# Norms between two products cut into two halves of the tokens, with their roots in PSUM, and sixteen steps of w_out dealt among the steps of the recurrent mixer

## The edit

At each of the four seams from a mixer to its network, from a network to the next mixer and from the last network to the second block, a function `seam` on each engine replaces the last group of the old product, the two norms and the first group of the new product. It works on two halves of 256 tokens. Products of the last group are cut to 256 columns; the two last blocks are done for the first half, then for the second half, with the ones products of the first half's norms among them; then the first group of the next product follows for the first half, with the ones products of the second half among it, and for the second half. The root of each norm stays in its PSUM bank, where the vector engine reads it, and squares of `x` go round three buffers and are summed by TensorE alone. The low part of one block a seam is made by the vector engine instead of GpSimd. In the mixer, four times four steps of `w_out` are placed among the later steps, ahead of the eight that were there. The diff, cut to its core:

```diff
@@ -148,6 +149,7 @@
         else:
             follow = [b for gemv in gemv_blocks("mod2", A["w_mod_2"][0], 0, 6) for b in (gemv, None)]
         follow = deque(follow)
+        follow.extendleft([None] * 2)
         for step in MLP_ORDER:
             q = int(step[-1])
             if step[:2] == "up":
@@ -201,11 +203,15 @@
     norms(2, 2, 3)
     norms(1, 4, 5)
     add("head", 1, 4)
+    order.append(("out", 4))
     add("head", 3, 0)
+    order.append(("out", 4))
     add("head", 1, 5)
     norms(0, 6, 7)
     add("head", 2, 3)
+    order.append(("out", 4))
     add("head", 3, 1, 2)
+    order.append(("out", 4))
     norms(2, 4, 5)
     norms(1, 6, 7)
     add("head", 2, 4, 5)
...
@@ -414,6 +420,8 @@
                 n_split += 1
         split_keys = [key for key, _, is_split in plan if is_split]
 
+        split_by_vector = [(key, 0, 1) for key in (*(f"up0_{l}" for l in range(DEPTH)), "glu10", "q2")]
...
         def x_at(c, n):
-            return (x_even, x_odd)[n % 2].at(n) if c == "in" else x_new.at(c, n)
+            return (x_even, x_odd)[n % 2].at(n) if c == "in" else x_new.at(c, n, 1)
+
+        def square_place(n):
+            return (ssum, sq_ring[1], sq_ring[0])[n % 3]
+
+        def half_of(bank, s):
+
+            if s is None:
+                return banks.of[bank][:, :], full.at(*bank)
+            n = bank[-1]
+            pair = (*bank[:-1], n - n % 2, s)
+            return banks.of[pair][:, HALF[n % 2]], full.at(*pair)
 
         order = mixer_order()
 
...
+            def finish_half(c, s):
+
+                bank = ("sum_square", c)
+                ps = banks.of[bank] if s else banks.take(bank, (res_prod, (c, DT - 1, 1)))
+                if s:
+                    pe.wait_ge(*res_prod.at(c, DT - 1, 0))
+                pe.wait_ge(*sq_added.at(c, "post", DT - 2, s))
+                pe.e.matmul(ps[:, HALF[s]], ones[:, :], ssum[:, HALF[s]], start=True, stop=False)
+                pe.wait_ge(*squared.at(c, "post", DT - 1, s))
+                pe.e.matmul(ps[:, HALF[s]], ones[:, :], sq_ring[1][:, HALF[s]], start=False, stop=True).then_inc(
+                    full.mark(*bank, s), 1)
+                if s:
+                    banks.release(bank)
+
+            def square_half(c, n, s):
+
+                bank = ("mean_square", c)
+                ps = banks.take(bank, (h_tmp, (c, DT - 1, 1))) if (n, s) == (1, 0) else banks.of[bank]
+                if s:
+                    pe.wait_ge(*h_tmp.at(c, DT - 1, 0))
+                for i in (n - 1, n):
+                    pe.wait_ge(*squared.at(c, i, s))
+                    m = pe.e.matmul(ps[:, HALF[s]], ones[:, :], square_place(i)[:, HALF[s]], start=i == 0, stop=i == DT - 1)
+                    m.then_inc(full.mark(*bank, s) if i == DT - 1 else sq_read.mark(c, i, s), 1)
+                if (n, s) == (DT - 1, 1):
+                    banks.release(bank)
+
+            def seam(c, last, c2, first, beside=None):
+
+
+                key, kt, rhs, bank, drained = last
+                n_kh = kt // 4
+
+                def half(ps, blk, m, k, operand, s, start, stop):
+                    hi, lo, ready = operand
+                    pe.wait_ge(*ready)
+                    return three(ps, slot_of[blk], 512 * k + P * m, hi[:, HALF[s]], lo[:, HALF[s]], start, stop)
+
+                def take_pairs(s):
+                    return [banks.take((*bank(n), s), drained(n + 1, s)) for n in (4, 6)]
+
+                pair = [take_pairs(0), take_pairs(1) if n_kh > 2 else None]
+                for kh in range(n_kh - 2):
+                    blk = (key, 1, kh)
+                    feed.drop(blk)
+                    block_ready(blk)
+                    for m in range(4):
+                        for s in range(2):
+                            for k in range(4):
+                                mm = half(pair[s][m // 2][:, HALF[m % 2]], blk, m, k, rhs(4 * kh + k), s,
+                                          kh == 0 and k == 0 and m % 2 == 0, False)
+                    read_by[blk] = block_read, blk
+                    mm.then_inc(block_read.mark(*blk), 1)
+                beside_b = {(0, 1): [(finish_half, c, 0)], (1, 0): [(square_half, c2, 1, 0)],
+                            (1, 1): [(square_half, c2, 3, 0)],
+                            (1, 2): [(square_half, c2, 5, 0), (square_half, c2, 7, 0)]}
+                for j in range(2):
+                    kh = n_kh - 2 + j
+                    blk = (key, 1, kh)
+                    feed.drop(blk)
+                    for two in range(2):
+                        block_ready(blk, [two])
+                        for m in range(4):
+                            for k in (2 * two, 2 * two + 1):
+                                mm = half(pair[0][m // 2][:, HALF[m % 2]], blk, m, k, rhs(4 * kh + k), 0,
+                                          kh == 0 and k == 0 and m % 2 == 0, j == 1 and k == 3)
+                            if j and two and m % 2:
+                                mm.then_inc(banks.close((*bank(4 + m - 1), 0)), 1)
+                if pair[1] is None:
+                    pair[1] = take_pairs(1)
+                for j in range(2):
+                    kh = n_kh - 2 + j
+                    blk = (key, 1, kh)
+                    for m in range(4):
+                        for do, *which in beside_b.get((j, m), ()):
+                            do(*which)
+                        for k in range(4):
+                            mm = half(pair[1][m // 2][:, HALF[m % 2]], blk, m, k, rhs(4 * kh + k), 1,
+                                      kh == 0 and k == 0 and m % 2 == 0, j == 1 and k == 3)
+                        if j and m % 2:
+                            mm.then_inc(banks.close((*bank(4 + m - 1), 1)), 1)
+                    if j == 0:
+                        read_by[blk] = block_read, blk
+                        mm.then_inc(block_read.mark(*blk), 1)
+                    else:
+                        read_by[blk] = full, (*bank(6), 1)
+
+                key, rhs, bank, drained = first
+                ps = [banks.take(bank(m), drained(m)) for m in range(4)]
+                beside_a = {(0, 2, 0): (finish_half, c, 1), (1, 1, 0): (square_half, c2, 1, 1),
+                            (1, 2, 0): (square_half, c2, 3, 1), (1, 3, 0): (square_half, c2, 5, 1),
+                            (1, 3, 2): (square_half, c2, 7, 1)}
+                for j in range(2):
+                    blk = (key, 0, j)
+                    feed.drop(blk)
+                    for k in range(4):
+                        block_ready(blk, [k // 2])
+                        for m in range(4):
+                            if (j, k, m) in beside_a:
+                                do, *which = beside_a[j, k, m]
+                                do(*which)
+                            half(ps[m][:, HALF[0]], blk, m, k, rhs(4 * j + k, 0), 0, j == 0 and k == 0,
+                                 j == 1 and k == 3)
+                blk = (key, 0, 0)
+                for k in range(4):
+                    for m in range(4):
+                        mm = half(ps[m][:, HALF[1]], blk, m, k, rhs(k, 1), 1, k == 0, False)
+                read_by[blk] = block_read, blk
+                mm.then_inc(block_read.mark(*blk), 1)
+                blk = (key, 0, 1)
+                for m in range(4):
+                    if m and beside:
+                        beside(m - 1)
+                    for k in range(4):
+                        mm = half(ps[m][:, HALF[1]], blk, m, k, rhs(4 + k, 1), 1, False, k == 3)
+                    mm.then_inc(banks.close(bank(m)), 1)
+                read_by[blk] = full, bank(3)
+                feed.ahead()
+                if beside:
...
@@ -807,23 +965,31 @@
                             next(steps)
                 for _ in steps:
                     pass
-                for _ in w_out(1):
-                    pass
-                finish_square(c)
                 c = f"mlp{l}"
-                mean_square(c)
                 h = h_tile(c)
+                seam(f"mix{l}", (f"w_out{l}", 2 * DT, mixed, lambda n: ("w_out", l, n),
+                                 lambda n, s: (y_copied, (f"mix{l}", n, s))),
...
-                                 lambda n: (y_copied, (c, n)) if q == 0 else (y_added, (c, q, n)))
-                finish_square(c)
+                            gemm(f"{step}_{l}", g, DT, f_tile(q), lambda n: ("down", l, q, n),
+                                 lambda n: (y_copied, (c, n, 1)) if q == 0 else (y_added, (c, q, n, 1)))
+                last = (f"down3_{l}", DT, f_tile(3), lambda n: ("down", l, 3, n),
+                        lambda n, s: (y_added, (c, 3, n, s)))
+                if l < DEPTH - 1:
+                    seam(c, last, f"mix{l + 1}", (f"glu{l + 1}0", h_tile(f"mix{l + 1}"), glu_bank(l + 1, 0),
+                                                  glu_drained(l + 1, 0)))
+                else:
+                    seam(c, last, "second", ("q2", h_tile("second"), lambda n: ("q2", n),
```

(184 more changed lines are left out.)

228 lines of the change are left out of this document (111 added, 117 removed).

## The program it belongs to

```python
def rms_norm(x, g):
    xf = x.astype(jnp.float32)
    y = xf * lax.rsqrt(jnp.mean(xf * xf, axis=-1, keepdims=True) + EPS)
    return (y * g.astype(jnp.float32)).astype(x.dtype)

def mixer(h, ...):
    u = h @ w_in.astype(h.dtype)
    ...
    return jnp.concatenate([h_m, a], axis=-1) @ w_out.astype(h.dtype)

def first_block(x, c, ...):
    ...
    for l in range(DEPTH):
        ...
        h = rms_norm(x, g_pre_mix[l]) * (1 + sc_mix) + sh_mix
        y = mixer(h, ...)
        x = x + gt_mix * rms_norm(y, g_post_mix[l])

        h = rms_norm(x, g_pre_mlp[l]) * (1 + sc_mlp) + sh_mlp
        f = jnp.square(jax.nn.relu(h @ w_ff1[l])) @ w_ff2[l]
        x = x + gt_mlp * rms_norm(f, g_post_mlp[l])
    return x

def second_block(x, ...):
    ...
        h = _rmsnorm(x, pre_g[i]) * (1.0 + sc[:, None, :]) + sh[:, None, :]
        ...
        x = x + gt[:, None, :] * _rmsnorm(y, post_g[i])
    return x
```

## Where the time went without the edit

| what | value |
|---|---|
| median of 3 runs | 2648.16 us (2647.52 to 2648.18) |
| profiled execution, its own time | 2647.85 us |
| span of the profile | 2646.5 us, granted clock 0.949 |
| PE busy | 2416.2 us, 91% |
| DVE, ACT, POOL busy | 1000.4, 1009.6, 1116.5 us |
| chain that ended last | PE 77%, DVE 10%, ACT 7%, POOL 2% |

### Profiler output for the unedited kernel

How to read it: one execution, slowest core, us unless ns; L and a number is a source line. 1 busy time by engine, 2 the same in 40 slices (tenths; PEclk the granted TensorE clock), 3 DMA queues, 4 the chain that set the end, 5 groups by cost and what they waited for, 6 DMA issues and landing times.

```text
span 2646.5 us, 28684 instructions
## 1 busy us (share of the span) xinstructions
PE 2416.2 (91%) x11181; PEld 1848.8 (70%) x11181; DVE 1000.4 (38%) x1872; ACT 1009.6 (38%) x1651; POOL 1116.5 (42%) x616
## 2 busy tenths in 40 slices
PE   5999889799999989987989999996999898999997
PEld 2777647577777758764756777784788666888886
DVE  1678852231112169985213111214221582203322
ACT  2335564333323232556434332324222573322323
POOL 1347724333334534773443343353442322444443
PEclk7999989899999989998989999997999998999998
DMA  6544301244553323220133443332222111343331
GB/s 215 193 159 151 104 1 58 85 159 159 168 177 133 96 96 93 84 64 17 48 96 103 136 131 119 116 96 88 64 67 63 45 25 46 98 128 96 95 96 48
DMA packets 166678, 265.72 MB, mean 100 GB/s; under 512 B 28304, under 2 KB 52368, under 8 KB 166544
## 3 DMA queue, kind: packets, MB, share of 16 engines
q1 hardware_dynamic: 158192, 249.54, 29.6%
q10 hardware_dynamic: 8352, 14.35, 1.6%
HBM read 255.46 MB, written 8.39 MB: 100 GB/s over the span
## 4 chain that ended last, share of the span: by engine, by line
PE 77%; DVE 10%; ACT 7%; POOL 2%; issue 2%; DMA 1%; SPq 0%; DVEq 0%; ACTq 0%
PE bank L571 23%; PE bank L573 22%; PE bank L572 22%; DVE bank L1751 3%; DVE acc L1777 2%; PE bank L541 2%; DVE y L1656 1%; POOL w_lo L2122 1%; PE bank L860 1%; POOL conv_acc L2168 1%; DVE x_all L1650 1%; PE bank L846 1%; PE bank L553 1%; PE bank L836 1%; DMA w_raw<-in_w_ada 1%
## 5 line engine op out<-in xcount | busy, mean ns | idle before, releaser
L2122 POOL TENSOR_TENSOR w_lo<-w_raw,w_hi 128x1024 fp32r<-128x1024 f32 x344 | 815.4, 2392 | 1065.2 <-ACT w_hi L1043 1064.6
L571 PE MATMUL bank<-h_hi,w_lo 128*128 128x512 f32 x1728 | 697.7, 404 | 52.7 <-POOL w_lo L2122 24.4
L573 PE MATMUL bank<-h_hi,w_hi 128*128 128x512 f32 x1728 | 679.5, 393 | 0.0
L572 PE MATMUL bank<-h_lo,w_hi 128*128 128x512 f32 x1728 | 679.3, 393 | 0.0
L1043 ACT ACTIVATE w_hi<-w_raw 128x1024 fp32r<-128x1024 f32 x344 | 341.7, 1041 | 840.6 <-PE bank L573 811.3
L571 PEld LDWEIGHTS bank<-h_hi,w_lo 128*128 128x128 f32 x1728 | 328.0, 190 | 178.1 <-issue 101.4
L573 PEld LDWEIGHTS bank<-h_hi,w_hi 128*128 128x128 f32 x1728 | 328.1, 190 | 70.9
L572 PEld LDWEIGHTS bank<-h_lo,w_hi 128*128 128x128 f32 x1728 | 329.0, 190 | 66.4 <-issue 3.1
L1751 DVE SCALAR_TENSOR_TENSOR bank<-a_pad,params,bank 128x512 f32<-128x512 f32 x406 | 276.0, 754 | 1.9
L571 PE MATMUL bank<-f_hi,w_lo 128*128 128x512 f32 x512 | 203.9, 398 | 7.7 <-DVE columns L1596 7.7
L573 PE MATMUL bank<-f_hi,w_hi 128*128 128x512 f32 x512 | 201.1, 393 | 0.0
(11 more groups left out here) (287 smaller groups left out, 3223.7 us busy)
## 6 DMA issues: line engine op xcount, KB each, us to landing
w_raw<-in_w_ff SPq DMA_DIRECT2D x128, 512.0 KB, 4.3
w_raw<-in_w_in SPq DMA_DIRECT2D x112, 512.0 KB, 3.7
w_raw<-in_w_ada SPq DMA_DIRECT2D x96, 512.0 KB, 4.8
w_raw<-in_w_in SPq DMA_DIRECT2D x64, 256.0 KB, 3.1
w_raw<-in_w_out SPq DMA_DIRECT2D x32, 512.0 KB, 3.8
w_raw<-in_w_mod SPq DMA_DIRECT2D x24, 512.0 KB, 5.7
x_spill<-x_all ACTq DMA_DIRECT2D x3, 2048.0 KB, 10.3
x_old<-x_spill ACTq DMA_DIRECT2D x2, 2048.0 KB, 9.1
```

Of the source, the lines that this page charges most:

```text
L571: pe.e.matmul(ps, w_lo[t][:, c0:c0 + P], hi, start=first, stop=False, skip_group_check=True)
L572: pe.e.matmul(ps, w_hi[t][:, c0:c0 + P], lo, start=False, stop=False, skip_group_check=True)
L573: return pe.e.matmul(ps, w_hi[t][:, c0:c0 + P], hi, start=False, stop=last, skip_group_check=True)
L2122: pool.e.tensor_tensor(w_lo[t][:, place], raw[s][:, 0:size], w_hi[t][:, place].bitcast(F32), ALU.subtract).then_inc(raw_free[s], 1)
```

## A guess before measuring

The prediction took TensorE to bound the kernel where the change acts, standing still at four seams. It summed 2648 - 56 for the seams - 8 for the mixer steps = 2584 us, range 2556 to 2618.

## On the chip

Change in run time: -0.84%.

The changed kernel takes 2626.57 us as the median of four runs (2619.21 to 2627.60), against 2647.84 us before. The ratio is 0.9916 with a 95% interval of 0.9897 to 0.9935: faster by about 21 us. The prediction of 2584 us had the direction right and missed the size; the time lies above its range.

What follows compares the result with a forecast made beforehand.

Steps and rivals of the forecast that it cites:

- The seams, forecast at -56 us: At the four seams between products, cutting each into two halves of 256 tokens was to save 14 us each, 56 in all.
- The mechanism: At each seam, TensorE has products of one half of the tokens while the other half's chain runs on other engines.
- The cost of an old seam: At each old seam, 27.8 us without a product plus some 3 us of slow start: about 31 us, four of them 124.
- The cost of the new seam: At each halved seam, 3 us for cutting products, 7 of ones products and about 7 of stall were to remain.
- the halving: In the seams, 960 products cut into two of 256 columns were to gain about 12 us in all, 3 a seam.
- The idle time and the ones products: At each new seam, a stall of about 7 us with the new blocks' weights, and twenty short ones products, about 7 us.
- A rival forecast: In the seams, ones products' stops lower the clock; 960 short products at half speed add 112 us, near 2696; slower 0.09.
- the same 14 us: Net saving forecast for each of the four seams: 31 - 3 - 7 - 7 = 14 us.
- The dealt steps, forecast at -8 us: In the recurrent mixer, sixteen steps of 0.68 us fall partly into TensorE's gaps, saving 4 us a layer, 8 in all.

## Afterwards

### Why the size was wrong

The kernel became 21 us faster because the halved seams keep TensorE in products: with them alone it took 2612.96 us against 2646.51, 33.6 us less. The sixteen steps of `w_out` that were dealt among the steps of the mixer took about 13 us of that away. A seam is here the stretch from the last column group of one part's product to the end of the first group of the next part's.

**The seams, forecast at -56 us, gave about -34.** The mechanism was the forecast one: at the first seam TensorE had stood without a product from 501.50 to 529.34 us, and now the next product follows 0.54 us after the last. This is the main cause of the measured gain. What was mis-sized is what stays behind.

- The cost of an old seam was put at 31 us. At the first seam the trace of the kernel before has 15.6 us idle, 11.8 us of ones products (matmuls with a matrix of ones, which sum the squares for a norm) and about 3 us of products slowed by the clock: 30.7 us, as forecast. The seam from the first network to the second mixer had 29.5 us: 73.2 us from 899.58 to 972.75, less 43.7 for its 192 products.
- The cost of the new seam was put at 17 us: 3 for the halving, 7 of ones products and 7 of stall. At the first seam it is 20: 5.4 us idle up to its last product, 7.7 us of ones products, and 7.1 us for the halving. The idle time and the ones products were right within 2 us. The halving was forecast from products at full clock, and 576 of them at 0.119 us do make 68.5 us against 65.5 for 288 whole ones at 0.2275, 3 us more. But they took 72.6, 4.1 us above that. Of this, 1.5 us is what eight products lose at full clock, each the first behind a block of ones products: the next product starts 0.31 us later instead of 0.12. Another 1.3 us is the clock. TensorE waited 2.64 us for the squares of the second half; over 528 to 533 us the granted clock was 0.66, a mean of both levels of 1.2 and 2.4 GHz, and the eleven products from 529.66 to 532.30 took 2.6 us instead of 1.3. The rest is spread thinly over the others.
- A rival forecast, in which half of the 1,920 short products run at half speed and cost 112 us, came true only for those eleven of 576 products in the first seam.
- The sum gave every seam the same 14 us. By the starts of the same events in both traces, the first gave 9.9 and the one after the first network 8.4. The last gave only 4.7, for a reason that the forecast did not look for: GpSimd builds the rotation matrix of the second block where its program reaches that block, and in the new order that is behind 4.64 us of work on the next weights. TensorE's first rope product waited 5.54 us. With the dealt steps left out the kernel took 2612.96 us, and with the matrix also built at the start 2607.40 us, 5.6 us less; the intervals of the two overlap, but the wait fell to 1.25 us.

**The dealt steps, forecast at -8 us, cost about 13.** This step failed in its sign. The forecast saw TensorE busy for only 61.87 of 80 us in the mixer and took the rest for room that other products can fill. The traces have the two mixers 7.7 and 5.2 us longer. Dealing alone, on the kernel before, took 2660.71 us against 2646.51.

What costs is the hold on PSUM banks, and a run shows it: with only the four banks of w_out's first group taken at that early place, and no product put there, the kernel took 2627.44 us, against 2612.96 without the dealing and 2626.57 with it. A group keeps its banks from its first product to its last, and in this mixer the heads and the convolution norms turn over the same banks at the same time. With four of eight gone, the transposes of v waited 6.47 us for a bank that the scalar engine had yet to read, 1.32 us without the hold. The Trainium skill, "PSUM — Partial Sum Buffer", section "Specifications (TRN2)", gives eight banks in each partition. The kernel allots eight in turn; no trace counts them, but the hold on four made the mixers 135.8 and 134.9 us long, against 130.0 and 129.9.

The dealt products add no loss to that, since the changed kernel is no slower than the one that only holds the banks (0.9916 and 0.9927 of the kernel before, with intervals that overlap), but they bring no gain either. In the first mixer the last head's products with v end 77.7 us after the mixer's first row without dealing, 91.2 us with the banks held, and 93.5 us with the products dealt as well: up to there the products fill the waiting that their own group made. From there to the end of w_out's first group 44.6 us pass with the banks held and 42.3 with the dealing, which has 10 us of products fewer left; part of what was not gained is a wait of 3.58 us for the low part of a convolution tile. Without the eight older steps, which stand at that wait, one run took 2622.3 us, with mixers of 131.6 and 134.8 us, so up to some 4 us of the 13 may lie there. That the dealt products also delay the other engines by standing ahead of the small ones is not needed to explain the loss; no run dealt them without holding the banks, so it is not excluded.

**What stays open.** Halving, the roots in PSUM and the squares summed by TensorE alone came together in each seam and were not tried apart. How far a shorter stop at the second half's squares would keep the clock up was not tried either. The first mixer of two kernels without dealing was 130.0 and 127.2 us long, so the parts of the 13 us are not known more closely than some 3 us.

### What to carry to other kernels

Idle time of an engine is room only if the work put there takes nothing that its neighbours turn over: before an accumulating group is begun early, count the PSUM banks that it holds until its last product. A wait whose releaser makes nothing that the waiting instruction reads points to a wait for a buffer: look for who holds it before more work is put there. (No run here tried to free a bank.) When a stage is pulled ahead, look at what the other engines' programs have in front of its small inputs, as the rotation matrix here, and make those early.

### What the runs showed of the hardware that was not expected

The ones products became cheaper although there were more of them: in the first seam twelve instructions on 512 columns took 11.8 us, in a stretch with a granted clock of 0.58, and forty on 256 columns took 7.7 us among other products. The clock of TensorE fell within a seam that was mostly busy: it was 1.00 from 517.4 to 528.0 us, 0.66 from 528 to 533 us, after a stop of 2.64 us, and 1.00 again from 533 us on. Behind each of eight blocks of ones products in that seam, at full clock too, the first product took 0.31 us to the next start, where most products took 0.12.
